# Three more temporary raw buffers, another choice of buffer, and a later x_own load in an eight-core encoder block

## What was changed

Three buffers are added to the ring: h over hT, b over emb and o over hs, each until a given unit. The ring takes, among the buffers that are free no later than what an earlier load has already waited for, the one with the nearest end of life. The load of x_own moves from place `U_FF + 2` of the order to `U_FF + 14` and waits for unit outh 3 instead of n_mm. Besides, the sum of squares (`stat`) is taken after k0 3, one of the six splits made ahead is left for later, `window_rows(3)` follows `k_scale(0)`, two units of outp precede `scores(1, ...)`, and `pooled_mix(1)` precedes `weigh(1, ...)`.

```diff
-SLOTS = {"raw": 9, "e": 2, "g": 4, "k": 4, "n": 3, "x": 7, "l": 5, "p": 4, "y": 2, "m": 3, "w": 6}
+SLOTS = {"raw": 9, "e": 2, "g": 4, "k": 4, "n": 3, "x": 7, "l": 5, "p": 4, "y": 2, "m": 3, "w": 6, "h": 1, "o": 1, "b": 1}
...
-SHORT = {"e": UNIT["k1", 5], "l": UNIT["outh", 3]}
+SHORT = {"e": UNIT["k1", 5], "l": UNIT["outh", 3], "h": UNIT["outh", 3], "o": UNIT["outh", 15], "b": UNIT["ff1", 7]}
+X_OWN = U_FF + 14
...
-        "n": UNIT["x", 1], "x": XX_END, "l": UNIT["k1", 2], "p": UNIT["x", 7] + 1, "y": UNIT["v1", 7] + 1, "m": U_OUTH}
+        "n": UNIT["x", 1], "x": XX_END, "l": UNIT["k1", 2], "p": UNIT["x", 7] + 1, "y": UNIT["v1", 7] + 1, "m": U_OUTH,
+        "h": XX_END, "o": UNIT["o1", 7] + 1, "b": XX_END}
...
 def ring(units, free_at, kinds=None):
 
-    free, uses, last, out = list(free_at), [0] * len(free_at), [None] * len(free_at), {}
+    free, uses, last, out, reached = list(free_at), [0] * len(free_at), [None] * len(free_at), {}, 0
     for u in units:
         slots = [s for s in range(len(free)) if kinds is None or u <= SHORT.get(kinds[s], UNITS)]
-        slot = min(slots, key=lambda s: (free[s], -1 if last[s] is None else last[s]))
+        ready = [s for s in slots if free[s] <= reached]
+        if ready and kinds:
+            slot = min(ready, key=lambda s: (SHORT.get(kinds[s], UNITS), free[s]))
+        else:
+            slot = min(slots, key=lambda s: (free[s], -1 if last[s] is None else last[s]))
+        reached = max(reached, free[slot])
...
-                if u == U_FF + 2:
-                    sp.wait_ge(n_mm, 1)
+                if u == X_OWN:
+                    sp.wait_ge(unit_done, SHORT["h"] + 1)
+                    sp.wait_ge(em_mm, 1)
                     sp.dma_start(hT[:, :, :], x_own.rearrange("p (k t) -> p k t", t=T)).then_inc(own_in, 16)
...
                 if i == 3:
                     gate_columns()
-                if i == 4:
                     stat()
...
             own_turn("p0")
             pool_unit(1)
+            own_turn("p1")
+            outp(0)
+            outp(1)
             scores(1, 0)
             scores(1, 1)
-            own_turn("p1")
-            for j in range(OUTP_MID):
+            for j in range(2, OUTP_MID):
                 outp(j)
...
-                upto(min(j + 1, 6))
+                upto(min(j + 1, 5))
...
-            after("k0", 4)
+            lows("k0", 3)
             act.wait_ge(stat_mm, 1)
...
-                upto(min(j + 1, 6))
+                upto(min(j + 1, 5))
...
-            lows("k0", 4)
+            lows("k0", 3)
             dve.wait_ge(row_ready, 1)
...
             dve.wait_ge(win_in, 16)
+            lows("k0", 4)
             window_rows(0)
...
-            window_rows(3)
-            dve.wait_ge(unit_done, UNIT["k0", 7] + 1)
             k_scale(0)
             lows("k1", 0)
+            window_rows(3)
...
             weights_low(0)
+            pooled_mix(1)
             weigh(1, 0)
             weigh(1, 1)
-            pooled_mix(1)
             weights_low(1)
```

More of the change, by code:

```diff
@@ L264, in build @@
         nsb = scratch[:, 0:1024]
+        raw_h = hT[:, :, :].rearrange("p k t -> p (k t)").unsqueeze(1)
+        raw_b = emb[:, :, :].rearrange("p k t -> p (k t)").unsqueeze(1)
+        raw_o = hs[:, :, :].rearrange("p b s -> p (b s)").unsqueeze(1)
         gw = ts[:, :].rearrange("p (k c) -> p k c", k=KT)
@@ L326, in raw_of @@
             return {"raw": raw, "e": raw_e, "g": raw_g, "k": raw_k, "n": raw_n, "x": raw_x, "l": raw_l,
-                    "p": raw_p, "y": raw_y, "w": raw_w}[kind][:, s, :]
+                    "p": raw_p, "y": raw_y, "w": raw_w, "h": raw_h, "o": raw_o, "b": raw_b}[kind][:, s, :]
         def hi_of(u):
```

## What the kernel has to compute

```python
xn = rms_norm(h, g_mix_pre)
q, k, v, o, gi, gf, u = split(xn @ w_in)            # 8 heads of 128, and 1024 for pooling
q, k = split(silu(causal_depthwise_conv(concat(q, k), conv)))   # 4 taps
cell = rms_norm(mlstm(q, k, v, gi + b_i, log_sigmoid(gf + b_f)), g_mlstm)
h_ml = sigmoid(o) * cell
h_pool = multiscale_pool(u, w_pool, pool_scale)     # trailing windows 2, 4, 8, 16
h = h + rms_norm(concat(h_ml, h_pool) @ w_out, g_mix_post)
ff = square(relu(rms_norm(h, g_ff_pre) @ w_ff1)) @ w_ff2        # 2048 -> 8192 -> 2048
h = h + rms_norm(ff, g_ff_post)
gate = sigmoid(rms_norm(h, g_ple_gate) @ w_ple_gate)
h = h + rms_norm((p @ w_ple_proj) * gate, g_ple_post)
```

## Where the time went without the edit

| | |
|---|---|
| time, median of 3 runs | 759.61 us (758.52 to 760.87) |
| the profiled execution | 758.89 us; span of its slowest core 757.1 us |
| spans of the 8 cores | 749.9 to 757.1 us, granted clock 0.978 to 0.985 |
| busy share | PE 85%, PEld 42%, DVE 27%, ACT 16% |
| read from HBM | 222.36 MB, 294 GB/s over the span |
| chain that ended last | PE 47%, DMA 46%, DVE 5% |
| longest wait of PE: L440 for DVE scratch, L1106 | 6.3 us, once |
| wait of PE L559 for ACT kf, L873 | 2.9 us, once |
| issue of a load to its landing | 18 to 19 us |

### One profiled run, no edit

How to read it: one execution, slowest core, us unless ns; L and a number is a source line. 1 busy time by engine, 2 the same in 40 slices (tenths; PEclk the granted TensorE clock), 3 DMA queues, 4 the chain that set the end, 5 groups by cost and what they waited for, 6 DMA issues and landing times.

```text
span 757.1 us, 7583 instructions; the slowest of 8 cores (749.9 to 757.1 us)
## 1 busy us (share of the span) xinstructions
PE 641.2 (85%) x3166; PEld 318.4 (42%) x3166; DVE 203.9 (27%) x323; ACT 120.2 (16%) x174; POOL 5.2 (1%) x13
## 2 busy tenths in 40 slices
PE   7999799999799999999877777677777767779976
PEld 6765666776567775533211121121111211115523
DVE  7769584537535111410000000000000000001313
ACT  6632053311521111110000000000000000001201
POOL 0100000000000000000000000000000000000000
PEclk9999799999799999999999999999999999999999
DMA  8975359778999958999999999999999999999991
GB/s 253 325 226 175 104 171 312 239 234 260 328 345 320 339 174 275 337 328 332 342 327 333 329 332 340 321 344 337 331 340 323 335 332 332 338 328 340 327 332 61
DMA packets 64801, 223.38 MB, mean 295 GB/s; under 512 B 9208, under 2 KB 9464, under 8 KB 64768
## 3 DMA queue, kind: packets, MB, share of 16 engines
q1 hardware_dynamic: 64768, 222.91, 89.5%
HBM read 222.36 MB, written 0.52 MB: 294 GB/s over the span
## 4 chain that ended last, share of the span: by engine, by line
PE 47%; DMA 46%; DVE 5%; issue 1%; ACT 1%; SPq 0%; DVEq 0%; ACTq 0%
DMA raw_x<-stream 12%; DMA raw<-stream 11%; PE psB L582 11%; PE psA L440 6%; PE psA L441 6%; PE psA L442 6%; DMA raw_g<-stream 5%; DMA raw_p<-stream 5%; DMA raw_w<-stream 5%; DMA scratch<-stream 5%; PE psA L582 3%; DMA raw_n<-stream 2%; PE psA L597 2%; PE psA L497 2%; PE psB L519 2%; PE psA L603 2%
## 5 line engine op out<-in xcount | busy, mean ns | idle before, releaser
L1380 DVE SCALAR_TENSOR_TENSOR qf<-psA,rowp 128x256 f32<-128x256 f32 x16 | 6.8, 424 | 322.6 <-PE psA L597 322.6
L1009 ACT ACTIVATE hs<-psA 128x512 f32<-128x512 f32 x16 | 9.6, 597 | 331.5 <-PE psA L582 331.5
L440 PE MATMUL psA<-xx,wh 128*128 128x512 f32 x128 | 53.3, 417 | 9.8 <-DVE scratch L1106 6.3
L441 PE MATMUL psA<-xx,wh 128*128 128x512 f32 x128 | 52.1, 407 | 0.0
L442 PE MATMUL psA<-xx,wl 128*128 128x512 f32 x128 | 52.0, 406 | 0.0
L582 PE MATMUL psA<-raw,zf 128*64 128x512 f32 x116 | 31.2, 641 | 10.5 <-DMA raw<-stream 10.3
L440 PEld LDWEIGHTS psA<-xx,wh 128*128 128x128 f32 x128 | 25.0, 196 | 22.9 <-issue 10.4
L838 ACT ACTIVATE wh<-raw 128x1024 fp32r<-128x1024 f32 x23 | 24.2, 1055 | 61.6 <-PE psA L442 50.3
L582 PE MATMUL psB<-raw,qf 128*64 128x512 f32 x100 | 27.0, 628 | 6.0 <-DMA raw<-stream 5.9
L1054 DVE TENSOR_TENSOR wl<-raw,wh 128x1024 fp32r<-128x1024 f32 x23 | 27.9, 1221 | 13.4 <-ACT wh L838 13.3
L582 PE MATMUL psB<-raw_x,qf 128*64 128x512 f32 x96 | 25.5, 615 | 5.9 <-DMA raw_x<-stream 5.6
(11 more groups left out here) (281 smaller groups left out, 872.3 us busy)
## 6 DMA issues: line engine op xcount, KB each, us to landing
raw<-stream SPq DMA_DIRECT2D x126, 512.0 KB, 18.4
raw_x<-stream SPq DMA_DIRECT2D x61, 512.0 KB, 18.6
raw_w<-stream SPq DMA_DIRECT2D x42, 512.0 KB, 19.0
raw_g<-stream SPq DMA_DIRECT2D x35, 512.0 KB, 18.8
raw_k<-stream SPq DMA_DIRECT2D x31, 512.0 KB, 19.1
raw_p<-stream SPq DMA_DIRECT2D x28, 512.0 KB, 19.0
raw_n<-stream SPq DMA_DIRECT2D x24, 512.0 KB, 19.1
raw_l<-stream SPq DMA_DIRECT2D x18, 512.0 KB, 9.9
```

Source lines behind the costliest of these rows:

```text
L440: pe.matmul(out, a[0], b[0], start=first, stop=False)
L441: pe.matmul(out, a[0], b[1], start=False, stop=False)
L1009: act.activation(hs[:, c % 2, :], psA[:, S * (c % 2):S * (c % 2 + 1)], ACT.Copy).then_inc(hs_ready, 1)
L1380: link(dve.scalar_tensor_tensor(out=r, in0=hidden_tile(c), scalar=0.0, in1=over_tiles(rowp[:, 1, :], NT), op0=ALU.max, op1=ALU.mult))
```

## Timing with the edit

Faster: a run takes 2.3% less time than it did.

The changed kernel takes 742.04 us (median of 4, 741.68 to 743.67) against 759.99 us (median of 4), a ratio of 0.977 (95% interval 0.9748 to 0.9792): 18 us faster, with 742 forecast. Where the cores of a die stand at a lower clock, an execution takes longer, and the ratios are taken over the others.

The account below looks back on a forecast made before the run. Transfers were taken to set the pace from about 350 us, so the last pause before it counts. 759.6 - 9 (x_own later) - 9 (early moves) = 741.6, stated as 742 us, between 735 and 751 in 8 cases of 10.

Parts of the forecast that it names:

- What bounds the end: From about 350 us transfers set the pace, DMA share 1.00 at 333 GB/s; the last pause's end and units left count.
- x_own, 9 us: Pause at 275 to 286 us: twelve units land early, 18.8 us ahead, restart 9.9 us later, so 9 us gained.
- TensorE earlier, 9 us: Early moves bring outh 3 forward: shorter k_scale(0) wait, less slow clock, filled wait before second scores; together 9 us.
- the first stretch: TensorE's 6.3 us wait for k_scale(0): earlier statistics and later window_rows(3) take 5.5 us, perhaps 2 us of slow clock.
- two output units ahead of the second scores, 1.5 us: Before the second scores, two output units fill 1.5 us of TensorE's 2.9 us wait.
- Together 9 us, which pass to the end, as the transfers still pause afterwards.: The early moves' 9 us reach the kernel's end in full, added to x_own's 9 us, since transfers still pause.
- The buffers: Ring: w, x, k, p regions free for most of twelve units; o, b hold two more; h, end-of-life choice only secure this.
- The way to slower: At the pause: buffers not free, queue loads no more, outh 3 wait prolongs it 9.9 us: 769 us; slower given 0.03.

## Afterwards

### Why the prediction was right in its time and off in its parts

The kernel went from 760.0 to 742.0 us (ratio 0.977, 0.9748 to 0.9792), and 742 had been forecast as 759.6 - 9 - 9. The main cause is that a pause of the transfers ahead of a stretch bound by transfers is gone: it was 12.6 us between 265 and 300 us (median of the cores) and is 0.2 us. Two parts of the change close it, and what they bring overlaps: the load of x_own, the core's own tokens, no longer stands in the queue of loads ahead of twelve weight units, and TensorE reaches the product n_mm, which let that load go before, 10.3 us earlier. Spans below are medians of cores at a granted clock of 0.97 or more, against the kernel before on the same chip; the experiments ran on two other chips than the result.

**What bounds the end.** The prediction said that from 350 us on the transfers set the pace, so that only the last pause and the units still to come count. This held: the DMA share from 350 to 700 us is 1.00 before and after (core 1), at 334 and 333 GB/s, and the gain goes with the time without transfers that is taken out. In the changed kernel that is 12.4 us between 265 and 300 us and 3.3 us between 60 and 120 us (29.4 to 26.1), together 15.7 of the 17.1 us of the spans. In the other six kernels the two agree within 2 us, where the pauses of the kernel before are those of the first chip.

**x_own, 9 us.** The prediction took twelve more units of 1.57 us in the pause, less a release 9.9 us later. With only this moved, the kernel's spans were 9.9 us shorter (746.4 against 756.3 us) and its median 8.0 us. The step was right. The old buffers sufficed for the twelve units: the pause fell from 12.6 to 2.4 us on the cores at full clock.

**TensorE earlier, 9 us.** The sum was near, 10.3 us at the product n_mm (281.4 to 271.1 us, medians of 8 cores), but its terms were not. Of the first stretch, 5.5 us of a 6.3 us wait and 2 us of slow clock were expected; 4.2 us came (TensorE reached the transposes of the gates at 84.3 instead of 88.6 us). The wait shrank by 3.7 us, as VectorE now does k_scale(0), for which TensorE waits, ahead of the three operations of window_rows(3), 1.2 us each. The earlier statistics brought nothing to the later stages: VectorE reached the next gate step at 57.7 instead of 57.3 us on the slowest cores, because that step waits for a product which TensorE still gives after k0 5. The prediction did not follow the chain to this product. That k_scale(0) is the cause is read from the two traces; it was not run alone.

**The mis-sized term: two output units ahead of the second scores, 1.5 us.** They brought some 6 us: from the product em_mm, which closes the gates' part at about 100 us, to n_mm it took 178.1 us before and 172.0 us after. The prediction counted only how much of the 2.9 us wait they fill. It did not count that TensorE's granted clock falls to 0.50 behind that wait: 0.62, 0.50 and 0.85 in the three windows from 195 to 210 us on core 1 before, and 1.00 in all three after. With these units put back behind the scores, the low clock was back on all eight cores, the way from em_mm to n_mm took 178.5 us, and the spans lost 3.8 us, across two chips. With eight products of ones put into the wait instead, which do none of the layer's work, the clock stayed at 1.00 on all eight cores and it took 173.8 us; the spans were 2.8 us shorter than without these products, on the same chip. So 4.7 us of the 6.5 between 178.5 and 172.0 are the clock, and 1.8 us the work moved into the wait (6.1 and 1.2 us when the medians are taken of each core's own difference). The Trainium skill, "TensorE: Matmul & The Clock Gate", Part 1, describes a gate that halves the clock of an idle array and releases it upon activity. These windows agree with the halving, from 1.00 to 0.50; TensorE counts as busy for 5.00 of 5.00 us in the window at 0.50, so here the low level outlasted the wait.

**"Together 9 us, which pass to the end, as the transfers still pause afterwards."** This step failed: in the changed kernel hardly any pause was left. With TensorE's earlier order alone the spans were 9.9 us shorter, with the load of x_own alone moved 9.9 us too, and with both, and the buffers of before, 16.5 us, not 19.8. On top of a moved x_own the early order adds 6.6 us, and on top of the early order x_own adds 6.6 us. The two halves of the sum were each a little too small for the part alone (9 against 9.9 us), and adding them in full was 3.3 us too much. That the total came out at 742 is thus in part luck: a first stretch priced too high (7.5 us for 4.2), a second too low (1.5 us for some 6) and an overlap left out nearly cancel.

**The buffers.** The prediction said that the new buffers o and b hold two more of the twelve units, and that h and the choice by end of life only secure this. The first did not happen: in the trace of the changed kernel the last loads into the memory of the three (hs is o, hT is h, emb is b) are issued by 213.4 us, and none of the twelve units, which are issued between then and x_own at 288.0 us, lands there (timeline of SyncE's queue, slowest core after):

```profile
200.59 1.05 SPq L390 DMA_DIRECT2D hs<-stream  x1
208.52 0.43 SPq L390 DMA_DIRECT2D hT<-x_tok  x1
212.37 1.07 SPq L390 DMA_DIRECT2D emb<-stream  x1
```

With the ring of before and all else changed, the spans were 16.5 us shorter against 17.1, which across chips is no clear difference; in the pair that keeps x_own in its old place, o, b and the choice brought 1.2 us, less than the executions of one kernel differ by. The buffers and the choice are thus the smallest part, and no gain of theirs is shown. What holds the queue is the order of the loads and when buffers come free.

The way to slower, a queue that can't load more during the pause, would have shown as a pause of some 20 us; none of the runs with the moved load shows more than 3.7 us on its median core at full clock.

### What to carry to other kernels

Where transfers bind the rest of a kernel, look for the last stretch in which they stand still, see which entry of the in-order load queue is waiting there, and put that entry later, if its reader allows it (one other place was tried here, twelve units on). More buffers brought 1.2 us at most while that entry blocked. A wait of TensorE can cost more than its length: behind the one of 2.9 us the low clock cost another 4.7 us, while shortening the one of 6.3 us by 3.7 us gave 4.2. So read the clock of the windows after a wait before pricing what fills it. Gains that feed the same pause do not add up: bound the sum by the pause, and read all cores, as the slowest one after may be slow for a reason of its own.

### What the runs showed of the hardware that was not expected

The low clock came although no single wait of TensorE in the stretch was longer than 2.9 us: on core 1 before, the waits between 187 and 196 us were 0.70, 0.75 and 2.92 us (timeline of TensorE: start, duration, instruction; the wait before it and what ended it in square brackets), with small products between.

```profile
188.54 1.10 PE L543 MATMUL psB<-comb,ts 128*128 128x64 f32 x8 [0.70 <-ACT ts L897]
190.39 1.10 PE L543 MATMUL psB<-comb,ts 128*128 128x64 f32 x8 [0.75 <-ACT ts L897]
191.42 1.08 PE L572 MATMUL psB<-raw,pp 128*64 128x256 f32 x8
195.42 6.38 PE L559 MATMUL psA<-qf,kf 128*128 128x64 f32 x32 [2.92 <-ACT kf L873]
```

With 0.70, 0.75 and 0.70 us in the changed kernel the clock stayed at 1.00 there on seven of eight cores; on the eighth it fell all the same, with the same instructions (0.77, 0.50 and 0.71 in the windows from 185 to 200 us), and that core's n_mm came at 276.0 us against 268.3 to 273.7 us on the others. It is the slowest core of the profiled run. Of the three other kernels with this order of TensorE, two had one such core of eight and one had none. Why it falls on those cores is open.

Cores of one chip running one program differ in this way within an execution, which is why the slowest cores' traces gave 6 us where the median of eight gave 10.
